# FFN of a hybrid decoder layer: alternating up and down tiles replaced by an up phase and a down phase with seven half-size products

### What does this kernel compute?

```python
def swiglu(h, w_in, w_out):
    gate, up = jnp.split(h @ w_in, 2, axis=-1)
    return (jax.nn.silu(gate) * up) @ w_out
...
        h2 = rms_norm(x) * (1 + sc2) + sh2
        x = x + g2 * swiglu(h2, w_ffn_in[i], w_ffn_out[i])
    return x
```

### What was edited?

Tile 2 becomes plain, so 19 tiles (3 to 21) use the seven products. The order becomes: down step of tiles 0 and 1, the 19 up tiles in a row, down step of tiles 20 and 21, then twelve "late" pairs. The outputs of tiles 2 to 19 are kept for later: for each two of them VectorE forms three sums beside the four quarters, and SyncE stores the seven operands to a tensor in HBM. In the late phase the down product of these 18 tiles is done as three spans of six tiles; each span loads its seven operands over the place of x and of the sums of x, splits them into high and low, and runs four pairs of output tiles. A late pair is again seven products, of 9 matmuls each (63 where the plain form has 72), with weight pieces 384 wide, made by the same code of ScalarE and GpSimd from `raw_a` and `raw_b`, each now loaded by two transfers. The output is transposed, copied and stored in quarters within the last span and behind it, where it was in halves of eight behind the last down step.

```diff
-FIRST_FAST = 2
+
+
+FIRST_FAST = 3
 DOWNS = FF // P // FF_GROUP
-ITEMS = [("up", 2), ("down", 0)]
-ITEMS += [item for i in range(1, DOWNS - 1) for item in (("up", 2 * i + 1), ("up", 2 * i + 2), ("down", i))]
-ITEMS += [("up", 2 * DOWNS - 1), ("down", DOWNS - 1)]
-PIECES = {"up": 7, "down": 4}
+STAGED0, SPAN, SPANS, M_PAIRS = 2, 6, 3, 4
+HALF_SPAN = SPAN // 2
+assert STAGED0 + SPAN * SPANS == 2 * DOWNS - 2
+ITEMS = [("down", 0)] + [("up", i) for i in range(FIRST_FAST, 2 * DOWNS)] + [("down", DOWNS - 1)]
+ITEMS += [("late", n) for n in range(SPANS * M_PAIRS)]
+PIECES = {"up": 7, "down": 4, "late": 7}
+WIDTH = {"up": 512, "down": 512, "late": HALF_SPAN * P}
+LOADS = {"up": 1, "down": 1, "late": 2}
...
+        O_B11, O_B21, O_T2, O_T1, O_T3, O_B22, O_T4 = range(7)
+        hop = nc.dram_tensor("hidden_sums", (SPANS * 7 * P, HALF_SPAN * 512), F32, kind="Internal").ap()
+        s_even, s_odd, s_sums = s_st[0], s_st[1], s_st[2:4]
+
...
+        PLACES = [x_place(4, 0), x_place(0, 0), sum_place((16, 1), (9, 2)), sum_place((20, 1), (1, 2)), sum_place((8, 2), (0, 2)),
+                  x_place(0, 1), x_place(4, 1), sum_place((7, 8), (27, 1)), hid_place(), rest_place()]
+        OUT_PLACES = (16, 17, 18, 9, 11, 13, 20, 21, 22, 1, 3, 5, 6, 14, 19, 32)
+
...
+        MADE_IN = {}
+        for span in range(1, SPANS):
+            pair, n = M_PAIRS * (span - 1), 7 * span
+            MADE_IN.update({(pair + 1, 4): (n,), (pair + 1, 5): (n + 1,), (pair + 2, 4): (n + 2,), (pair + 3, 4): (n + 3,),
+                            (pair + 3, 5): (n + 4,), (pair + 4, 0): (n + 5, n + 6)})
+
...
+            def store_sums(pair):
+
+                def store(o, src, made):
+
+                    dst = operand_rows(pair // HALF_SPAN, o)[:, pair % HALF_SPAN * 512:(pair % HALF_SPAN + 1) * 512]
+                    sp.dma_start(dst, src).then_inc(made, 16)
+                t2, t3, t4 = sum_stages(pair)
+                sp.wait_ge(c_d, late(c_d, ALL_SUMS + 4 * pair + 4))
+                store(O_B11, heven[0], s_even)
+                store(O_T1, heven[1], s_even)
+                store(O_B21, hodd[0], s_odd)
+                store(O_B22, hodd[1], s_odd)
+                store(O_T2, t2, s_sums[pair % 2])
+                store(O_T3, t3, s_sums[pair % 2])
+                store(O_T4, t4, s_sums[pair % 2])
+
+            def load_operand(span, o):
+
+                n = 7 * span + o
+                if span == 0:
+                    all_stored(sp)
+                    sp.wait_ge(f_used, late(f_used, PIECE0["up", 2 * DOWNS - 1] + o + 1))
+                    if o == O_T3:
+                        sp.wait_ge(m_hl, upto(4))
+                elif n < len(PLACES):
+                    sp.wait_ge(f_used, late(f_used, PIECE0["down", DOWNS - 1] + 4))
+                else:
+                    before = n - len(PLACES)
+                    sp.wait_ge(f_used, late(f_used, PIECE0["late", before // 7 * M_PAIRS + M_PAIRS - 1] + before % 7 + 1))
+                src = operand_rows(span, o).rearrange("p (k n) -> p k n", k=HALF_SPAN)
+                for dst, k0 in operand_place(n)[2]:
+                    sp.dma_start(dst, src[:, k0:k0 + dst.shape[1], :]).then_inc(operand_loaded(n)[0], 16)
+
...
             for n, (kind, i) in enumerate(ITEMS):
+                if kind == "up" and i % 2 == 1 and i >= 5:
+                    store_sums((i - 5) // 2)
+                elif kind == "down" and i > 0:
+                    for o in (O_B11, O_B21, O_T2):
+                        load_operand(0, o)
+                elif kind == "late":
+                    span, p = i // M_PAIRS, i % M_PAIRS
+                    if span > 0 and p == 0:
+                        for o in (O_T1, O_T3, O_B22):
+                            load_operand(span, o)
+                    if span + 1 < SPANS and p == 1:
+                        for o in (O_B11, O_B21, O_T2):
+                            load_operand(span + 1, o)
+                    if span == SPANS - 1 and p >= 2:
+                        for j in range(4):
+                            store_out(4 * (p - 2) + j)
                 for part, raw in enumerate((raw_a, raw_b)):
                     if n == 0:
-                        sp.wait_ge(s_wsplit, upto(Block("ffn", part).before + 1))
-                    elif ITEMS[n - 1][0] == "up":
-                        if part == 0:
-                            sp.wait_ge(f_s, late(f_s, sums_before(n)))
-                        else:
-                            sp.wait_ge(f_lo, late(f_lo, PIECE0[ITEMS[n]]))
+                        sp.wait_ge(s_wsplit, upto(Block("ffn", 2 + part).before + 1))
+                    elif ITEMS[n - 1][0] == "down":
+                        sp.wait_ge(f_lo, late(f_lo, PIECE0[ITEMS[n - 1]] + 2 * part + 2))
+                    elif part == 0:
+                        sp.wait_ge(f_s, late(f_s, sums_before(n)))
                     else:
-                        sp.wait_ge(f_lo, late(f_lo, PIECE0[ITEMS[n - 1]] + 2 * part + 2))
+                        sp.wait_ge(f_lo, late(f_lo, PIECE0[ITEMS[n]]))
+                    if kind == "late":
+                        row0, m = (STAGED0 + i // M_PAIRS * SPAN) * P, 2 * (i % M_PAIRS) + part
+                        src = wo[row0:row0 + SPAN * P, m * P:(m + 1) * P].rearrange("(k two p) m -> two p k m", two=2, p=P)
+                        for khalf in range(2):
+                            dst = raw[:, khalf * 512:khalf * 512 + WIDTH["late"]].rearrange("p (k m) -> p k m", m=P)
+                            sp.dma_start(dst, src[khalf]).then_inc(s_fw[part], 16)
+                        continue
                     if kind == "up":
                         src, width = cols(wf, part * FF + i * P, P), P
                     else:
                         src, width = wo[i * 2 * P:(i + 1) * 2 * P, part * 512:(part + 1) * 512].rearrange("(k p) m -> p k m", p=P), 512
                     sp.dma_start(raw.rearrange("p (k m) -> p k m", m=width), src).then_inc(s_fw[part], 16)
...
-            for c in range(2):
+            for c in range(4):
                 split_block(pool, Block("ffn", c), 1024)
 
...
                 s0 = sums_before(n)
-                a11, a12, a21, a22 = raw_a[:, COLS[0]], raw_a[:, COLS[1]], raw_b[:, COLS[0]], raw_b[:, COLS[1]]
+                used = slice(0, WIDTH[item[0]])
+                a11, a12, a21, a22 = (raw[:, c][:, used] for raw in (raw_a, raw_b) for c in COLS)
+                sa, sb_ = sum_a[:, used], sum_b[:, used]
                 piece_low(item, PC_A11)
-                pool.wait_ge(s_fw[1], begun[s_fw[1].num] + 16 * (n + 1))
+                pool.wait_ge(s_fw[1], begun[s_fw[1].num] + weights_loaded(n))
                 if s0 > 0:
                     pool.wait_ge(f_lo, late(f_lo, PIECE0[item]))
-                gp.tensor_tensor(sum_a, a21, a22, ALU.add).then_inc(f_s, 1)
+                gp.tensor_tensor(sa, a21, a22, ALU.add).then_inc(f_s, 1)
                 piece_low(item, PC_A12)
                 pool.wait_ge(f_s, late(f_s, s0 + 1))
-                gp.tensor_tensor(sum_b, sum_a, a11, ALU.subtract).then_inc(f_s, 1)
+                gp.tensor_tensor(sb_, sa, a11, ALU.subtract).then_inc(f_s, 1)
                 piece_low(item, PC_S2)
                 piece_low(item, PC_S1)
                 pool.wait_ge(f_lo, late(f_lo, PIECE0[item] + PC_S1 + 1))
-                gp.tensor_tensor(sum_a, a11, a21, ALU.subtract).then_inc(f_s, 1)
+                gp.tensor_tensor(sa, a11, a21, ALU.subtract).then_inc(f_s, 1)
                 piece_low(item, PC_S3)
-                gp.tensor_tensor(sum_b, a12, sum_b, ALU.subtract).then_inc(f_s, 1)
+                gp.tensor_tensor(sb_, a12, sb_, ALU.subtract).then_inc(f_s, 1)
                 piece_low(item, PC_S4)
                 piece_low(item, PC_A22)
...
-            def half_product(r, x_of, bank, first):
+            up(Block("ffn", 2), Block("ffn", 3), 2)
...
-            def half_product(r, x_of, bank, first):
+            up(Block("ffn", 2), Block("ffn", 3), 2)
+
+            def half_product(r, x_of, bank, first, tiles=4):
 
                 pe.wait_ge(f_lo, late(f_lo, r + 1))
                 wh, wl = w_quarter(r)
-                for k in range(4):
+                for k in range(tiles):
                     w = [t[:, k * P:(k + 1) * P] for t in (wh, wl)]
                     xh, xl = x_of(k)
-                    ins = three_passes([ps[:, bank, :]], w, ([xh], [xl]), first and k == 0, k == 3, on=not first)
+                    ins = three_passes([ps[:, bank, :]], w, ([xh], [xl]), first and k == 0, k == tiles - 1, on=not first)
                 ins.then_inc(f_used, 1)
 
...
+            def late_pair(n):
+
+                q, r0, span, p = FAST + n, PIECE0["late", n], n // M_PAIRS, n % M_PAIRS
+                b1, d, c = product_banks(q)
+                out_pair = p if span == SPANS - 1 else None
+
+                def product(j, bank, first):
+
+                    if p == 0:
+                        pe.wait_ge(c_lo, late(c_lo, ALL_SUMS + 7 * span + j + 1))
```

(237 more changed lines are left out.)

167 lines of the change are left out of this document (120 added, 47 removed).

### What did one profiled run look like?

How to read it: one execution, slowest core, us unless ns; L and a number is a source line. 1 busy time by engine, 2 the same in 40 slices (tenths; PEclk the granted TensorE clock), 3 DMA queues, 4 the chain that set the end, 5 groups by cost and what they waited for, 6 DMA issues and landing times.

```text
span 2844.6 us, 60605 instructions
## 1 busy us (share of the span) xinstructions
PE 2766.9 (97%) x25587; PEld 2309.9 (81%) x25587; DVE 1530.8 (54%) x1682; ACT 925.6 (33%) x1395; POOL 923.7 (32%) x650
## 2 busy tenths in 40 slices
PE   5999999999999999999999999999998999999999
PEld 4798979798989898987878777888887788888887
DVE  4655555555454545478785667466658433333333
ACT  5312121212131313145555678111114332233322
POOL 1403030404040403034442111333333565566652
PEclk9999999999999999999999999999999999999999
DMA  6202020202020202033332112466411121111122
GB/s 213 70 21 60 21 63 18 68 13 72 9 77 4 77 3 68 3 122 121 115 120 57 38 57 82 126 218 196 134 56 30 45 64 55 45 52 53 52 63 78
DMA packets 224699, 201.93 MB, mean 71 GB/s; under 512 B 22369, under 2 KB 193467, under 8 KB 224443
## 3 DMA queue, kind: packets, MB, share of 16 engines
q1 hardware_dynamic: 210976, 150.70, 17.8%
q10 hardware_dynamic: 13467, 47.31, 4.7%
HBM read 167.57 MB, written 30.41 MB: 70 GB/s over the span
## 4 chain that ended last, share of the span: by engine, by line
PE 91%; DVE 3%; issue 2%; ACT 2%; POOL 1%; DMA 1%; SPq 0%; ACTq 0%; DVEq 0%; POOLq 0%
PE ps L296 67%; PE ps L1033 3%; PE ps L1047 3%; PE ps L1044 2%; PE ps L1011 2%; PE ps L1096 1%; PE ps L1233 1%; PE ps L1258 1%; PE ps L1001 1%; PE ps L1246 1%; PE ps L967 1%; PE ps L1080 1%; PE ps L1099 1%; PE ps L1053 1%; PE ps L1070 1%
## 5 line engine op out<-in xcount | busy, mean ns | idle before, releaser
L296 PE MATMUL ps<-x_hi,w_hi 128*128 128x512 f32 (+1 forms) x2224 | 746.5, 398 | 8.6 <-POOL w_lo L850 3.1
L296 PE MATMUL ps<-x_lo,w_hi 128*128 128x512 f32 (+1 forms) x2224 | 728.4, 390 | 0.0
L296 PE MATMUL ps<-x_hi,w_lo 128*128 128x512 f32 (+1 forms) x2224 | 728.4, 390 | 0.0
L286 POOL CAST w_hi<-w_raw 128x1024 fp32r<-128x1024 f32 (+2 forms) x159 | 147.6, 928 | 1529.9 <-PE ps L296 1290.4
L296 PEld LDWEIGHTS ps<-x_hi,w_hi 128*128 128x128 f32 (+1 forms) x2224 | 409.6, 187 | 112.1 <-issue 23.9
L296 PEld LDWEIGHTS ps<-x_hi,w_lo 128*128 128x128 f32 (+1 forms) x2224 | 416.5, 187 | 90.7
L296 PEld LDWEIGHTS ps<-x_lo,w_hi 128*128 128x128 f32 (+1 forms) x2224 | 416.9, 187 | 87.0
L288 POOL TENSOR_TENSOR w_lo<-w_raw,w_hi 128x1024 fp32r<-128x1024 f32 (+2 forms) x159 | 324.6, 2041 | 12.8
L296 PE MATMUL ps<-hid,w_hi 128*128 128x512 f32 (+1 forms) x928 | 255.7, 394 | 2.1 <-POOL w_lo L823 1.0
L296 PEld LDWEIGHTS ps<-hid,w_hi 128*128 128x128 f32 (+1 forms) x928 | 170.7, 188 | 44.6 <-issue 11.4
L850 POOL TENSOR_TENSOR w_lo<-w_raw,w_hi 128x512 fp32r<-128x512 f32 x104 | 141.2, 1362 | 147.6 <-ACT w_hi L1951 147.6
(11 more groups left out here) (318 smaller groups left out, 4203.3 us busy)
## 6 DMA issues: line engine op xcount, KB each, us to landing
w_raw<-in_w_in SPq DMA_DIRECT2D x78, 512.0 KB, 3.9
arena<-in_w_ada SPq DMA_DIRECT2D x48, 512.0 KB, 6.0
w_raw<-in_w_ffn_in SPq DMA_DIRECT2D x44, 512.0 KB, 3.8
arena<-gates_sig ACTq DMA_DIRECT2D x40, 512.0 KB, 4.2
gates_sig<-arena ACTq DMA_DIRECT2D x24, 512.0 KB, 2.7
w_raw<-in_w_ffn_out SPq DMA_DIRECT2D x22, 512.0 KB, 3.8
arena<-in_x SPq DMA_DIRECT2D x16, 512.0 KB, 6.7
y_a<-arena ACTq DMA_DIRECT2D x10, 512.0 KB, 2.6
```

Source lines behind the costliest of these rows:

```text
L286: nc.gpsimd.tensor_copy(hi, raw).then_inc(s_whi, 1)
L296: ins = nc.tensor.matmul(dst[h], wp, xp[h], start=first and m == 0, stop=last and m == 2, skip_group_check=on)
```

### How long did it take before?

| | |
|---|---|
| median of 3 runs | 2844.99 us (2844.57 to 2847.28) |
| profiled execution | 2846.58 us, span 2844.6 us |
| TensorE matmul busy | 2766.9 us, 97% of the span |
| VectorE busy | 1530.8 us, 54% |
| ScalarE busy | 925.6 us, 33% |
| GpSimd busy | 923.7 us, 32% |
| granted TensorE clock | 0.997 |
| FFN tiles 0 to 21 in the trace | from 2230 us to the end |

### What happened to the run time?

The edit cost 1.9% of the run time.

The kernel takes 2898.14 us (median of 4 runs, 2893.93 to 2905.72) against 2844.78 us before: ratio 1.0188, 95% interval 1.0172 to 1.0204. It is 53 us slower. The profiled execution spans 2896.5 us, 51.9 us more than before.

What follows compares the result with a forecast made beforehand. The prediction took TensorE as the bound where the change acts, but the weight-making loop as longer than TensorE's work in up tiles and late pairs. Sum: 2845 - 24 (matmuls, tail) + 36 + 28 = 2885 us, range 2855 to 2910.

Steps and rivals of the forecast that it cites:

- Matmuls saved, -21.9 us: On TensorE: 108 matmuls removed and 12 added for the plain third tile, 96 fewer at 0.228 us each, -21.9 us.
- Tail, -2 us: At the kernel's end: the final add takes 1.29 us; quarters in place of whole tiles save 2 us.
- Up phase, +36 us: 19 up tiles in a row: weight loop 2.2 us over TensorE's 19.1 us, 18 times, less some 3 us lead.
- Late phase, +28 us: Late pairs: weight loop about 17 us against TensorE's 14.4 us, 11 x 2.7 less 2 for the lead.
- Storing and loading the operands should mostly run beside this: Late phase: operand stores and loads mostly overlap the weight loop; the sum gives them no term.
- strongest way to the other side: Weight makers keep up with TensorE, so only matmuls count: about 2823 us; chance of faster by over 0.2%: 0.10.

### Why was the prediction right, and which of its terms were not?

The prediction said slower by 40 us, 2885 us; the kernel took 2898 us, 53 us more than before. The direction holds, and without the loop that makes the weights, which the prediction named, there is no loss: shortened, it left the kernel faster than before. How the loss is made up does not hold. The prediction gave the two phases' loss, 36 + 28 = 64 us, to this loop alone and nothing to the new stores, loads, splits and sums. The phases lost 88.6 us: 34 us were left with nearly all of that traffic cut, and 54.5 us were the traffic on top. A loop taken too long stood in for traffic put at nothing, and that the number came out near was luck: with the bare loop alone the kernel takes the time of before. Of the four terms of the sum two hold, two were too small by about 12 us each, and a gain of about 10 us at the start was missing, so the errors partly cancel.

- **The main cause, shown.** The makers of the weights are a loop: load a weight half, four sums and seven low parts on GpSimd with turns to ScalarE, then load again into the same single buffer. Lengthened by the new traffic it took 21 to 25 us a tile where TensorE needs 19.1 us, so the up phase (19 seven-product tiles in a row) took 411.8 us for 363.6 us of matmuls, and the late phase (the down product as twelve pairs) 218.3 us for 177.9 us. With GpSimd's four sums of the weights cut to 8 columns and nothing else changed, the up phase fell to 364.6 us, the late phase to 190.8 us, and the kernel took 2827.5 us, faster than before. In the kernel before, a down step without sums behind every second up tile gave the loop time to catch up, and TensorE had no wait there.
- **Matmuls saved, -21.9 us: held.** 108 fewer from tile 3 on, 12 more in the plain tile, at 0.228 us each.
- **Tail, -2 us: held**, 5.7 us after the last product where it was 7.4 us.
- **Up phase, +36 us: mis-sized.** It cost 48.2 us. The bare loop was taken too long, 20.8 to 21.8 us from two tiles of the kernel before, in both of which GpSimd's third sum took 2.27 us beside VectorE's work; with the stores and VectorE's sums of the hidden values cut to 8 columns the third sum took 1.30 us and the loop 20.0 us, and the phase lost only 15.4 us. The other 33 us are the traffic: 20 us went when the stores were moved behind the loads, and about 10 us are VectorE's sums, an estimate from the longer operations of GpSimd beside them.
- **Late phase, +28 us: mis-sized in the same way.** It cost 40.4 us. The loop of a pair was taken as 17 us; bare, it was 15.9 us against 14.4 us, and the phase with no operands loaded for its second and third span still lost 18.7 us. Loads and splits of the operands added 21.7 us.
- **"Storing and loading the operands should mostly run beside this": the step that failed.** Beside a loop that isn't the bound it did: with GpSimd's sums cut and all stores in place the up phase came within 1 us of TensorE's need. Beside the whole loop it didn't, and traffic that the sum had at nothing cost 54.5 us. Seven stores stand in SyncE's queue ahead of the next weights' loads in every second tile; with the stores moved behind these loads and nothing else, the kernel took 2881.1 us instead of 2898.1.
- **Missing: the start.** TensorE's wait of 7.84 us for the first seven-product tile, and two smaller ones, stood in the trace before; with a third plain tile ahead of it one of 2.94 us is left, about 8 us less. Tile 3 began 10.0 us earlier in the profiled execution; 3.2 us of this lie ahead of these waits and aren't explained. The sum had only the 2.7 us that the plain tile's 12 extra matmuls cost.

In all, the loop alone would have made the change worth nothing: with VectorE's sums and the stores cut to 8 columns, no operands loaded or split for the second and third span, and the loop of the weights whole, the kernel took 2844.9 us, the time of before. So the prediction's strongest way to the other side, a loop that shortens when it is the limit, came true in part: 20.0 us a tile and 15.9 us a pair, not short enough to keep up with TensorE.

### What carries over to other kernels?

When TensorE is 97% busy, look for the shortest slack among the engines that feed it: follow one buffer round its loop (load, use, last reader, load again), add the durations, and compare the sum with TensorE's time for the same work, for each kind of work that will stand in a row. A stretch of cheap work between costly ones is a rest for that loop, and a new order that saves matmuls can spend more than it saves by taking the rest away. Transfers and engine work that would be free beside a loop with slack are on the path once the loop is the bound, the order of issues in one queue included.

### What did the runs show of the hardware that was not expected?

- Issuing costs the queue time. Seven stores of 256 KB took SyncE about 3.8 us to issue, and the load behind them went out 3.0 us after its condition held; the median landing of one such store was 2.6 to 3.1 us. The Trainium skill, page "DMA: Bandwidth & Descriptors", section "Issuing engines are not separate DMA queues", calls the time to initiate a DMA usually small relative to the DMA; for one store that agrees (about 0.5 us against 2.6), for seven ahead of a load on the critical loop the measurement decides: 17 us of the kernel.
- GpSimd and VectorE slowed each other. The third sum on GpSimd took 1.62 us while VectorE formed sums from two operands, and 1.30 us without; VectorE's differences took 1.67 us in that time and 0.69 us where one began while GpSimd stood idle, as in these rows of VectorE's timeline after (GpSimd's idle time of 0.80 us before 2484.07 covers the start of the short one):

```profile
2482.15 1.67 DVE L2899 TENSOR_TENSOR under<-arena 128x512 f32<-128x512 f32 x1
2483.86 0.69 DVE L2901 TENSOR_TENSOR under<-under,arena 128x512 f32<-128x512 f32 x1
2484.47 1.80 DVE L2902 TENSOR_TENSOR under<-arena,under 128x512 f32<-128x512 f32 x1
```

  The Trainium skill, page "SBUF — State Buffer", section "SBUF: two separate sides", says that a VectorE operation with two SBUF inputs and a GpSimd operation that reads SBUF share one port pair, which the first to start holds for its whole length. The lengthened operations of both engines agree with that.
- The clock fell behind some waits. After TensorE's idle time of 3.05 us in the second late span the granted clock was 0.50, the lower of its two levels (1.2 GHz), for about 5 us, and 12 matmuls ran where 22 ran in the next 5 us (windows of the trace after: length, busy time and instructions of PE, PEld, DVE, ACT and POOL, granted clock, DMA share, GB/s):

```profile
2755.00:2760.00 5.00, 4.91 (x12) 3.89 (x13) 3.22 (x3) 1.98 (x5) 4.38 (x3) 0.50 0.29 85
2760.00:2765.00 5.00, 5.00 (x22) 4.07 (x21) 2.89 (x5) 0.00 (x0) 1.73 (x2) 0.91 0.23 66
```

  In five other places of the two phases, windows of 5 us show 0.69 to 0.85 (at 2355, 2540, 2710, 2785 and 2830 us). Before, the clock was 0.50 from 2205 to 2215 us, around the wait of 7.84 us of the first seven-product tile. Where GpSimd's loop is the limit, a slower TensorE need not lengthen the kernel, so what the clock cost isn't shown.
